# Attention's fillers dealt anew, norm signals per bank, an earlier first copy and earlier own loads in a hybrid encoder block

### What is the reference?

```python
h = _rmsnorm(x, norm_g)
proj = jnp.einsum('bsd,de->bse', h, w_in)                 # 1024 -> 7680
rq, rk, rv, rg, aq, ak, av, ag, mr, ma = _split_columns(proj)
ret = _group_norm(_bidir_retention(rq, rk * RET_DK ** -0.5, rv, ret_log_decay))   # 4 heads, chunks of 128
y_r = jnp.einsum('bse,ed->bsd', jax.nn.silu(rg) * ret, w_ret_o)
att = _window_attention(_rmsnorm(aq, q_norm_g), _rmsnorm(ak, k_norm_g), av, attn_sink)  # 16 query, 4 key heads
y_a = jnp.einsum('bse,ed->bsd', jax.nn.silu(ag) * att, w_attn_o)
merged = jax.nn.sigmoid(mr) * y_r + jax.nn.sigmoid(ma) * y_a
out = x + jnp.einsum('bsd,de->bse', merged, w_out)
```

### What was edited?

It has four parts. (1) In the first stage ScalarE runs two squares instead of six ahead of its first copy, and catches up two squares at a time. (2) The loads of the first three own tiles are issued ahead of the transposing DMA of outer tile 91 (the 92nd) and not behind the last one. (3) In retention the norm's activations signal after each bank (two heads) and not after the fourth head, and where a chunk has more than four fillers behind its outputs, ScalarE runs the norm behind the fourth. (4) Attention's fillers are dealt anew over the steps; the first query half moves into the stage before, the fourth and the second transpose into the loop; VectorE and GpSimd run the queries' sums, powers and norms at other places; `w_ao` is loaded at step 18 instead of 12.

```diff
     def sp_state(e):
+        e.wait_ge(v_w, 1)
         for t in range(XT0, NO, 2):
+            if t == 91:
+                for q in range(3):
+                    i = row_of(q)
+                    e.dma_start(out=xf[q], in_=x_d[128 * i:128 * (i + 1), :]).then_inc(d_xf[q], 16)
...
     def act_state(e):
-        for s in range(1, LEAD):
-            square(s)
+        square(1)
+        done = 2
         for t in range(NO):
...
-            if t + LEAD < NO:
-                square(t + LEAD)
-            elif t + LEAD < NO + 3:
-                own_square(e, t + LEAD - NO)
+            while done < NO + 3 and done <= min(t + LEAD, 2 * t + 2):
+                if done < NO:
+                    square(done)
+                else:
+                    own_square(e, done - NO)
+                done += 1
...
         def outputs(n):
-            if n >= 1:
-                e.wait_ge(a_tn, n)
             for h in range(4):
+                if n >= 1 and h % 2 == 0:
+                    e.wait_ge(a_tn, 2 * n - 1 + h // 2)
...
         def group_norm(n):
-            o.then_inc(a_tn, 1)
+                if h % 2:
+                    o.then_inc(a_tn, 1)
...
-            for g in FB[i]:
+            for j, g in enumerate(FB[i]):
+                if j == 4:
+                    group_norm(i)
...
-            group_norm(i)
+            if len(FB[i]) <= 4:
+                group_norm(i)
...
     def fillers():
-            if n:
-                F[s + 1].append(("ta", n - 1))
-                if n + 1 < NOWN:
-                    F[s + 1].append(("tq", n + 1))
-            if n + 2 < NOWN:
-                F[s + 1].append(("q", 2 * (n + 2)))
-                F[s + 4].append(("q", 2 * (n + 2) + 1))
             if b:
                 groups = branch_order(b - 1) + [("ag", 8 * b + j) for j in range(8)]
                 mine = groups[6 * t:6 * (t + 1)]
+                places = [0, 1, 3, 4, 4, 5] if t == 0 else [0, 1, 2, 3, 4, 5]
             else:
-                mine = [("mr", 20 + 6 * t + j) for j in range(6)] if t < 2 else [("ag", 2 * t + j) for j in range(2)]
-            places = [0, 0, 3, 3, 4, 5] if t == 0 else [0, 3] if b == 0 and t >= 2 else [0, 0, 2, 3, 3, 5]
+                mine = ([("mr", 20 + j) for j in range(12)] + [("ag", 4 + j) for j in range(4)])[4 * t:4 * (t + 1)]
+                places = [0, 2, 4, 5]
+            if n + 1 < NOWN:
+                F[s].append(("q", 2 * n + 3))
+                F[s + 3].append(("tq", n + 1))
+            if n:
+                F[s + 1].append(("ta", n - 1))
             for g, k in zip(mine, places):
                 F[s + k].append(g)
+            if n + 2 < NOWN:
+                F[s + 3].append(("q", 2 * n + 4))
...
     def kv_fillers():
+        F[18].append(("q", 0))
...
-    PRO = [("q", 0), ("ag", 0), ("q", 1), ("ag", 1), ("q", 2), ("tq", 0), ("ag", 2), ("q", 3), ("ag", 3), ("tq", 1)]
+    PRO = [("ag", 0), ("q", 1), ("ag", 1), ("ag", 2), ("q", 2), ("tq", 0), ("ag", 3)]
...
     def dve_att(e):
-        for g in PRO:
-            filler(g)
+        mean_square(0)
+        filler(("ag", 0))
+        norm_queries(0)
+        mean_square(1)
+        filler(("ag", 1))
+        norm_queries(1)
+        filler(("ag", 2))
+        mean_square(2)
+        filler(("ag", 3))
         table(0)
+        norm_queries(2)
         for s in range(NS):
+            k, i = s % 6, 2 * (s // 6) + 3
             if s + 1 < NS:
                 table(s + 1)
+            if k == 1 and i < 2 * NOWN:
+                mean_square(i)
+            elif k == 2 and i < 2 * NOWN:
+                norm_queries(i)
             for g in FILL[s]:
                 filler(g)
-            k, i = s % 6, 2 * (s // 6 + 2)
-            if k == 2 and i < 2 * NOWN:
-                mean_square(i)
-            elif k == 5 and i < 2 * NOWN:
+            if k == 4 and i + 1 < 2 * NOWN:
                 mean_square(i + 1)
+            elif k == 5 and i + 1 < 2 * NOWN:
+                norm_queries(i + 1)
             if s % 3 == 2:
                 normalise(s // 3)
-            if k == 3 and i < 2 * NOWN:
-                norm_queries(i)
-            elif k == 0 and 0 < s and i - 2 < 2 * NOWN:
-                norm_queries(i - 1)
```

More of the change, by code:

```diff
@@ L246, in own_normalise, with row_of, hT_of @@
                                op0=ALU.mult, op1=ALU.mult).then_inc(v_hn, 1)
+    def row_of(q):
+        return NT - 1 if q == 0 else NOWN if q == 1 else 17 - q
+    def hT_of(q):
+        return hT_halo[:, :, 0:128] if q == 0 else hT_halo[:, :, 128:256] if q == 1 else hT_tile(17 - q)
     def sp_state(e):
@@ L460, in build @@
     PS_BKV = [6, 7]
[L462 to L466, removed]
     def sp_own(e):
[L469 to L472, removed]
+        for q in range(3, NI):
+            e.wait_ge(v_hn, q - 2)
             i = row_of(q)
@@ L841, in pe_ret_filler @@
         elif kind == "z":
-            e.wait_ge(a_tn, i + 1)
+            e.wait_ge(a_tn, 2 * i + 2)
             for k in range(8):
@@ L1011, in shift @@
             if n >= 1:
-                e.wait_ge(a_tn, n)
+                e.wait_ge(a_tn, 2 * n)
             e.scalar_tensor_tensor(out=nmr, in0=mv[:, :, 0], scalar=-1.0, in1=rs, op0=ALU.mult,
@@ L1059, in pool_ret @@
             if i >= 1:
-                e.wait_ge(a_tn, i)
+                e.wait_ge(a_tn, 2 * i)
             e.tensor_tensor(out=rs, in0=rsin, in1=cvec[:, 2:3].to_broadcast([128, 4]), op=ALU.pow).then_inc(p_rs, 1)
@@ L1123, in build, with squares_of @@
     rec = A(46.9375, 32, F32, "p (r g) -> p r g", r=2)
+    def squares_of(i):
+        return att[:, 0:512] if i == 0 else qn[:, 512 * (i % 2):512 * (i % 2 + 1)]
     PS_S, PS_PV, PS_G = [[0, 1], [2, 3]], [4, 5], [6, 7]
@@ L1229, in dve_merge_gate, with pe_query, act_query @@
         e.scalar_tensor_tensor(out=y, in0=tmA[i % 2], scalar=1.0, in1=y, op0=ALU.add, op1=ALU.mult).then_inc(v_mr, 1)
+    def pe_query(e, i, bank):
+        if i == 0:
+            e.wait_ge(d_waq, 16)
+        for k in range(8):
+            o = e.matmul(bank, lhsT=hT_tile(i // 2)[:, k, :], rhs=w_aq[:, k, 512 * (i % 2):512 * (i % 2 + 1)],
+                         start=(k == 0), stop=(k == 7))
+        o.then_inc(t_qp, 1)
+    def act_query(e, i, bank):
+        e.wait_ge(t_qp, i + 1)
+        if i == 0:
+            e.wait_ge(v_ssk, 18)
+        else:
+            e.wait_ge(v_qn, i)
+        e.activation(out=qraw, in_=bank, func=AF.Copy).then_inc(a_qr, 1)
     def pe_attkv(e):
@@ L1256, in pe_attkv @@
                 else:
-                    e.wait_ge(a_tn, NOWN)
+                    e.wait_ge(a_tn, 2 * NOWN)
                 for c in range(2):
@@ L1265, in pe_attkv @@
                     pe_ret_out(e, g[1], banks[g_bank(g)])
+                elif g[0] == "q":
+                    pe_query(e, g[1], banks[g_bank(g)])
                 else:
@@ L1286, in act_attkv @@
                     act_ret_out(e, g[1], banks[g_bank(g)])
+                elif g[0] == "q":
+                    act_query(e, g[1], banks[g_bank(g)])
                 else:
@@ L1399, in filler @@
             if kind == "q":
[L1400 to L1406, removed]
+                pe_query(e, i, bank)
             elif kind == "tq":
@@ L1468, in filler @@
             if kind == "q":
[L1469 to L1474, removed]
+                act_query(e, i, bank)
             elif kind == "tq":
@@ L1542, in mean_square @@
             e.wait_ge(p_sq, i + 1)
-            e.tensor_reduce(out=ssa[:, 0:8], in_=qn[:, 512 * (i % 2):512 * (i % 2 + 1)].rearrange(
-                "p (h d) -> p h d", h=8), op=ALU.add, axis=AX.X).then_inc(v_ssa, 1)
+            e.tensor_reduce(out=ssa[:, 0:8], in_=squares_of(i).rearrange("p (h d) -> p h d", h=8), op=ALU.add, axis=AX.X).then_inc(v_ssa, 1)
             e.wait_ge(v_ssa, i + 1)
@@ L1553, in norm_queries @@
             e.wait_ge(p_rsa, i + 1)
+            if i == 0:
+                e.wait_ge(t_kt, 18)
             e.tensor_tensor(out=qn[:, 512 * c:512 * (c + 1)].rearrange("p (g r d) -> p r g d", g=4, r=2),
@@ L1561, in filler @@
             bank = banks[g_bank(g)]
-            if kind == "q" and i < 4:
-                mean_square(i)
-                norm_queries(i)
-            elif kind == "ta" and i % 4 == 3:
+            if kind == "ta" and i % 4 == 3:
                 b = i // 4
@@ L1613, in square @@
         def square(i):
-            c = i % 2
             e.wait_ge(a_qr, i + 1)
@@ L1617, in square @@
                 e.wait_ge(t_qt, i // 2)
-            elif i == 0:
-                e.wait_ge(t_kt, 18)
-            e.tensor_tensor(out=qn[:, 512 * c:512 * (c + 1)], in0=qraw, in1=qraw, op=ALU.mult).then_inc(p_sq, 1)
+            e.tensor_tensor(out=squares_of(i), in0=qraw, in1=qraw, op=ALU.mult).then_inc(p_sq, 1)
         def power(i):
@@ L1633, in add @@
                             op=ALU.add).then_inc(p_mg, 1)
-        for i in range(4):
+        for i in range(3):
             square(i)
@@ L1638, in pool_att @@
         for s in range(NS):
```

(7 more changed lines are left out.)

### What did one profiled run look like?

The page is one execution under the profiler, slowest core; times in us unless marked ns, Lnnn a source line. Parts: engine busy times, 40 slices in busy tenths (PEclk is TensorE's granted clock), DMA queues, the critical chain, the costliest instruction groups (busy, mean ns, idle before and its releaser), DMA issues.

```text
span 1282.6 us, 22420 instructions; the slowest of 8 cores (1277.1 to 1282.6 us)
## 1 busy us (share of the span) xinstructions
PE 1168.0 (91%) x7072; PEld 592.1 (46%) x7196; DVE 724.2 (56%) x1512; ACT 608.2 (47%) x932; POOL 301.6 (24%) x331
## 2 busy tenths in 40 slices
PE   1999999999999989988889899987889899989998
PEld 0554444444444444446555544433434444444443
DVE  4455555555555756656746634544566575566333
ACT  4754444444444257645555554434654555555200
POOL 3211111111100013221313214222235344243110
PEclk9999999999999989999999999998999999999999
DMA  9996776677775118214000096400120000003167
GB/s 162 144 155 94 105 115 99 100 107 105 110 115 100 49 51 164 66 23 61 2 1 1 3 140 101 66 1 1 24 43 2 1 2 1 1 1 67 66 207 252
DMA packets 83650, 93.37 MB, mean 73 GB/s; under 512 B 49872, under 2 KB 53200, under 8 KB 83536
## 3 DMA queue, kind: packets, MB, share of 16 engines
q0 software_dynamic: 29008, 52.50, 27.5%
q1 hardware_dynamic: 54528, 39.43, 12.5%
HBM read 124.48 MB, written 8.39 MB: 104 GB/s over the span
## 4 chain that ended last, share of the span: by engine, by line
PE 79%; issue 6%; ACT 6%; DVE 5%; POOL 2%; DMA 2%; DVEq 0%; ACTq 0%; POOLq 0%
PE ps_all L447 15%; PE ps_all L430 14%; PE ps_all L623 5%; PE ps_all L1213 4%; PE ps_all L1694 4%; PE ps_all L1404 4%; PE ps_all L1430 4%; PE ps_all L1439 4%; PE ps_all L875 4%; PE ps_all L861 3%; PE ps_all L1421 3%; PE ps_all L419 2%; PE ps_all L1249 2%; PE ps_all L853 2%; ACT arena L920 2%
## 5 line engine op out<-in xcount | busy, mean ns | idle before, releaser
L447 PE MATMUL ps_all<-arena 128*128 128x512 bf16 x872 | 211.2, 381 | 7.6 <-ACT arena L306 6.4
L430 PE MATMUL ps_all<-arena 128*128 128x512 bf16 x873 | 208.2, 379 | 1.2
L372 DVE TENSOR_TENSOR arena<-ps_all,arena 128x512 bf16<-128x512 f32 x112 | 77.5, 692 | 171.3 <-PE ps_all L447 169.5
L306 ACT ACTIVATE arena<-ps_all 128x1024 bf16<-128x1024 bf16 x68 | 69.6, 1024 | 199.7 <-PE ps_all L419 198.9
L447 PEld LDWEIGHTS ps_all<-arena 128*128 128x128 bf16 x896 | 87.6, 98 | 111.2 <-issue 8.3
L267 POOL DMA_DIRECT2D arena<-x x112 | 59.8, 536 | 315.5 <-PE ps_all L430 230.8
L430 PEld LDWEIGHTS ps_all<-arena 128*128 128x128 bf16 x896 | 85.1, 98 | 91.3 <-issue 0.3
L285 ACT ACTIVATE arena<-arena 128x1024 bf16<-128x1024 bf16 x112 | 117.9, 1053 | 9.6 <-DMA arena<-x 5.7
L1462 ACT ACTIVATE arena<-ps_all 128x1024 bf16<-128x1024 f32 x96 | 97.7, 1022 | 28.4 <-PE ps_all L1375 28.3
L623 PE MATMUL ps_all<-arena 128*128 128x512 bf16 x374 | 89.3, 388 | 3.6 <-ACT arena L479 3.1
L384 DVE SCALAR_TENSOR_TENSOR arena<-ps_all,arena 128x512 f32<-128x512 f32 x112 | 83.4, 745 | 0.0
(11 more groups left out here) (166 smaller groups left out, 1793.6 us busy)
## 6 DMA issues: line engine op xcount, KB each, us to landing
arena<-x POOLq DMA_DIRECT2D x112, 256.0 KB, 10.0
arena<-x SPq DMA_DIRECT2D x34, 512.0 KB, 5.5
arena<-w_in POOLq DMA_DIRECT2D x4, 2048.0 KB, 16.7
out<-arena SPq DMA_DIRECT2D x16, 512.0 KB, 3.8
arena<-w_in POOLq DMA_DIRECT2D x3, 1024.0 KB, 14.6
arena<-w_in POOLq DMA_DIRECT2D x1, 3072.0 KB, 26.0
arena<-w_in POOLq DMA_DIRECT2D x8, 256.0 KB, 11.4
arena<-w_ret_o POOLq DMA_DIRECT2D x1, 2048.0 KB, 19.7
```

Of the source, the lines that this page charges most:

```text
L430: o = e.matmul(banks[PS_J[u % 3]], lhsT=xr[s % RX][:, 128 * b:128 * (b + 1)], rhs=kp[s % RK], start=(j == 0), stop=(j == 7))
L447: o = e.matmul(banks[PS_K[s % 2]], lhsT=xTs[:, k, :], rhs=w_kg[:, k, :], start=(k == 0), stop=(k == 7))
```

### How fast was the old version?

| | before |
|---|---|
| median of 3 runs | 1284.66 us (1283.43 to 1284.76) |
| the profiled execution's own time | 1284.16 us |
| its span on the slowest core | 1282.6 us |
| spans of the 8 cores | 1277.1 to 1282.6 us |
| TensorE (PE) busy | 1168.0 us, 91% |
| VectorE (DVE) busy | 724.2 us, 56% |
| ScalarE (ACT) busy | 608.2 us, 47% |
| GpSimd (POOL) busy | 301.6 us, 24% |
| chain of waits that ended last | PE 79%, issue 6%, ACT 6%, DVE 5%, POOL 2%, DMA 2% |

### What happened to the run time?

The kernel now needs 1.3% less time.

| | before | after |
|---|---|---|
| median | 1284.41 us (4 runs) | 1267.72 us (1266.18 to 1269.38, 4 runs) |
| ratio, 95% interval | | 0.9871 [0.9853, 0.989] |
| span, slowest core | 1282.6 us (core 0) | 1267.7 us (core 7) |
| TensorE busy | 1168.0 us, 91% | 1176.5 us, 93% |

A forecast was written before the change was run, and what follows sets the result against it. TensorE, 91% busy, was taken to bound every stage touched, leaving its idle time and low clock to win: retention 11 + head 9 + loop 16 + start 3 = 39 us, from 1284.7 to about 1246 us, between 1232 and 1263.

The forecast's parts named there:

- The loop, forecast -16: Attention's loop: new deal, projection and transpose three steps apart, sums first, wins 16 us of 39 idle and low clock.
- Retention, forecast -11: Retention: signals per bank and a norm no longer behind copies win 11 us of 28 idle and low clock.
- the prediction's own rival: Retention: early norm blocks ScalarE on VectorE's shift; with the early query transpose, 1 to 2 us lost per chunk; slower 0.05.
- Head, forecast -9: Attention's head (855 to 890): moving the first query out wins 9 us of 15 idle and low clock.
- Start, forecast -3: Start: first projection begins 6 us earlier, but ScalarE owes two squares with each copy, so 3 us remain.
- Own loads, forecast 0: Own tiles' loads: no wait of TensorE's to remove, so 0 us.
- The way to the other side: Query transpose one step before its scores, early norm blocking ScalarE: 1 to 2 us per 16 chunks, 1290 us; slower 0.05.

### Why was the prediction wrong?

**Main cause.** The kernel became 1.3% faster (ratio 0.9871 [0.9853, 0.989]) by what two stages gave: the stretch from attention's key projections to its first scores went from 109.8 to 98.4 us, retention from 196.1 to 190.8. With attention dealt as before and the rest of the change kept, the kernel took 1277.5 us, 0.9934 of before, so the two halves of the gain are about equal. The kernel ended 22 us above the forecast of 1246 us, mainly because attention's loop gave nothing (320.7 us before, 321.9 after; medians of the eight cores 319.7 and 319.0), where 16 us were forecast, and because retention gave half of its 11. In the loop TensorE's waits only changed places: those with a named cause add up to 28.4 to 29.3 us before, by core, and 28.3 to 28.9 after.

**The loop, forecast -16, measured +1.2: the failed step.** The prediction said that projecting and transposing a query three steps apart, with the sums ahead of VectorE's other work, would end the transposes' wait. The wait for the projection's bank went (9.1 us), but that for the normalised queries rose in the loop from 6.6 us to 16.8. (The forecast counted 9.8 us of it as the loop's; 3.2 of them stood ahead of the loop.) Three steps are no time: what counts is the chain of copy, square, sum, power and norm against the TensorE work placed in those steps, and in the ninth block the chain took 7.9 us from the copy's start to the norm's end, and the transpose waited 2.9 us for it. Two runs show two links of it. With the power left out (1.84 us down to 0.40, so the queries' scale is wrong) the kernel took 1251.1 us, 0.9729 of before, and the loop 307.4: waits of 1.5 to 2.4 us in the early blocks fell to 0.7 to 0.9 or went. With the eight gate multiplies (2.8 us of VectorE, every fourth block) behind the norm and not ahead of it, it took 1261.9 us, 0.9814, and the loop 314.7: waits of 2.6 to 2.9 us fell to 1.2 to 1.8. The prediction named only the other VectorE work that the sums pass, and did not see what the norm now stands behind. It also did not count that one query projection and one transpose, about 2.2 us, moved from the stretch before into the loop, and with them a wait of 3.2 us, which is 2.4 us there.

**The loop's idle time was also read too large.** The prediction took it as 32.8 us of 330. The core that it was read from lacks 124 of 7196 matmuls, and where one is missing TensorE looks idle. From the first scores to the last attention transpose another core of the same execution, with all its records, shows 29.8 us idle and the core used 34.5, at the same length within 1 us. So the idle time was about 5 us less than it looked. The Trainium skill ("Perfetto Trace Analysis", opening note) calls matmul busy time a bad metric for how close a kernel is to its roofline, since matmuls are pipelined. No run here tests that reason: the 8.5 us by which busy time rose between the two slowest cores come from the missing records, as the cores with all of them show 1171.5 to 1176.4 us before and 1171.7 to 1176.5 after. Waits with a named cause were the safer basis.

**Retention, forecast -11, measured -5.3.** The prediction gave the 11 us to two things at once, signals per bank and a norm that no longer stands behind copies. With the norm back behind all of the chunk's fillers and the signals per bank kept, the stage took 186.2 us and the kernel 1261.8, 0.9817 of before. So the signals alone are worth 10 us (11 in the median of the cores), nearly all that was forecast for the two together, and the early place costs 4.6. That cost is the prediction's own rival, an early norm that blocks ScalarE on VectorE's shift (ScalarE idle for 3.1 us in the ninth chunk): real, but under a third of a microsecond a chunk, where 1 to 2 were priced.

**Head, forecast -9, measured -11.4.** The prediction had the first query half move from the fillers just ahead of the first scores into the keys' stage, and took 9 us for what idle time and low clock cost there. From the first key projection to the first scores the idle time fell from 11.0 us to 3.0 and the clock rose from 0.98 to 1.00, in keeping with that. But 2.2 us of the gain is work that moved to the loop, and 2.4 us is the wait that went with it, which leaves about 7: that 11.4 came out near 9 is in part luck.

**Start, forecast -3, measured -0.6** (-1.8 in the median of the cores). The prediction had the first projection start 6 us earlier and ScalarE's two squares with each copy give 3 back. It started 6.4 us earlier, as said. The next limit was not ScalarE's double squares but VectorE, which was in 8.6 us of memsets and scaled no product before they ended: the third projection waited 4.1 us. With the memsets spread behind the first eight products that wait was gone, waits for ScalarE's copies cost 1.7 us, and the stage ended 2.9 us earlier in the trace (1.8 in the median of the cores); the kernel's time in that run is too scattered to show it (0.9891 [0.9782, 0.9999]).

**Own loads, forecast 0.** The own tiles' stage is 0.5 us shorter on the slowest core and 0.7 longer in the median of the cores, so no gain is shown. The loads alone were not tried.

**The way to the other side**, a query transpose one step ahead of its scores together with the early norm, was priced at 1290 us. Of its two parts only the norm's is seen: the scores wait for no transposed query in the trace.

### What carries over to other kernels?

When a wait is taken away, price the next arrival at the same instruction before taking the whole wait as gain: follow its chain through every in-order engine, and list what now stands ahead of each link. "So many steps apart" is a distance only once the work in those steps is summed and compared with the chain. Where a change puts a better signal and a new place together, judge them apart; here one was worth 10 us and the other cost 4.6. And where two traces are compared stage by stage, take the medians of their cores: in one execution, with equal waits, the loop took 317.5 us on one core and 321.9 on another.

### What did the runs show of the hardware?

- A GpSimd operation on 128x8 numbers took 1.84 us in the mean raising to a power and 0.40 us multiplying. With 128x4 the power took 1.01 us, with 128x1 0.57: its time grew with the elements of a row. The same power on 128x8 took 1.64 us in the kernel before; what made it 0.2 us longer is not shown.
- A wait of 2.87 us was paid again by the clock: at a grant of 0.50 the eight matmuls behind it took 3.62 us and not 1.89, 1.7 us more. Three waits shortened by 3.9 us in all gave 7.2 us on the slowest cores and 5.7 in the median of the eight.
- Cores of one execution with the same waits differed by the clock alone: in the changed kernel's loop cores 1 and 7 were busy for 288.5 and 292.9 us with as many matmuls, at a granted clock of 0.98 and 0.97.
